# 512-column up-projections: the sixteen passes past w_hi first, then the sixteen past w_lo

## The diff under test

`unit_pair` waits for `w_hi` only, issues all sixteen 512-column passes past w_hi, and then calls `low_pair`, which waits for `w_lo` and issues the sixteen 256-column passes. `low_pair` is the function that was already used for the first units of each phase.

```diff
             def unit_pair(u, banks):
 
 
-                pe.wait_ge(lo_ready, u + 1)
+                pe.wait_ge(hi_ready, u + 1)
                 wh = w_hi[:, u % HIGH, :].rearrange("p (k m) -> p k m", k=DT)
-                wl = w_lo[:, u % LOW, :].rearrange("p (k m) -> p k m", k=DT)
                 for k in range(DT):
                     for m in range(2):
-                        c = slice(m * P, (m + 1) * P)
-                        pe.matmul(banks[:, m, :], wh[:, k, c], a_hl[:, k, :, :].rearrange("p e t -> p (e t)"),
+                        pe.matmul(banks[:, m, :], wh[:, k, m * P:(m + 1) * P], a_hl[:, k, :, :].rearrange("p e t -> p (e t)"),
                                   start=k == 0, stop=False, skip_group_check=True)
-                        mm = pe.matmul(banks[:, m, T:2 * T], wl[:, k, c], a_hi[:, k, :],
-                                       start=False, stop=k == DT - 1, skip_group_check=True)
-                mm.then_inc(unit_done, 1)
+                low_pair(u, banks)
```

## What the kernel has to compute

```python
def conv_ffn(x, w_up, conv_w, conv_b, w_down):
    h = causal_dwconv(x @ w_up, conv_w, conv_b)
    g, u = h[..., :D_FF], h[..., D_FF:]
    return (jax.nn.gelu(g) * u) @ w_down
...
def sq_relu_mlp(h, w_up, w_down):
    u = jnp.matmul(h, w_up)
    return jnp.matmul(jnp.square(jax.nn.relu(u)), w_down)
```

## Where the time went without the edit

| what | before |
|---|---|
| time, median of 3 (range) | 1122.97 us (1122.48 to 1123.53) |
| profiled execution: its time, its span | 1124.0 us, 1122.1 us |
| mean granted TensorE clock | 0.991 |
| PE busy | 1086.4 us, 97% |
| weight loads (PEld) busy | 949.8 us, 85% |
| DVE busy | 757.3 us, 67% |
| ACT busy | 633.9 us, 56% |
| share of PE in the chain that ended last | 78% |

### Profiler output for the unedited kernel

The page is one execution under the profiler, slowest core; times in us unless marked ns, Lnnn a source line. Parts: engine busy times, 40 slices in busy tenths (PEclk is TensorE's granted clock), DMA queues, the critical chain, the costliest instruction groups (busy, mean ns, idle before and its releaser), DMA issues.

```text
span 1122.1 us, 15867 instructions
## 1 busy us (share of the span) xinstructions
PE 1086.4 (97%) x6474; PEld 949.8 (85%) x6474; DVE 757.3 (67%) x883; ACT 633.9 (56%) x848; POOL 127.8 (11%) x131
## 2 busy tenths in 40 slices
PE   9999999999999989999997999999999998999997
PEld 8979888887899788888876888888899878888886
DVE  6877876767776668766767765656675546755554
ACT  7656755656555656665565343435568765443532
POOL 0001332120021164312200000000000000000000
PEclk9999999999999989999999999999999999999999
DMA  9836676553544455555542556464363333655551
GB/s 345 307 123 238 221 253 216 168 183 138 192 152 146 150 207 174 204 185 187 192 146 76 207 192 220 160 216 169 132 225 126 104 113 145 213 183 197 178 187 38
DMA packets 31143, 202.23 MB, mean 180 GB/s; under 512 B 3640, under 2 KB 3808, under 8 KB 8544
## 3 DMA queue, kind: packets, MB, share of 16 engines
q1 hardware_dynamic: 28032, 189.16, 48.0%
q0 software_dynamic: 3040, 12.07, 3.2%
HBM read 200.15 MB, written 2.63 MB: 181 GB/s over the span
## 4 chain that ended last, share of the span: by engine, by line
PE 78%; DVE 11%; ACT 4%; issue 3%; POOL 2%; DMA 1%; SPq 0%; DVEq 0%; ACTq 0%; POOLq 0%
PE wk L621 20%; PE wk L623 10%; PE acc L595 8%; PE acc L597 8%; PE acc L596 8%; PE wk L644 4%; DVE w_lo L296 4%; PE wk L595 3%; PE wk L597 3%; PE wk L596 3%; ACT w_hi L287 2%; PE wk L653 1%; DVE x L1469 1%; DVE region L1663 1%; PE acc L779 1%
## 5 line engine op out<-in xcount | busy, mean ns | idle before, releaser
L296 DVE TENSOR_TENSOR w_lo<-raw,w_hi 128x2048 fp32r<-128x2048 f32 x168 | 384.3, 2292 | 74.6 <-ACT w_hi L287 68.6
L621 PE MATMUL wk<-a_hl,w_hi 128*128 128x512 f32 x1024 | 365.2, 400 | 3.7 <-DVE region L1771 1.9
L287 ACT ACTIVATE w_hi<-raw 128x2048 fp32r<-128x2048 f32 x173 | 329.5, 1907 | 13.2 <-DMA raw<-ws 12.5
L623 PE MATMUL wk<-a_hl,w_lo 128*128 128x256 f32 x1024 | 288.0, 281 | 0.0
L621 PEld LDWEIGHTS wk<-a_hl,w_hi 128*128 128x128 f32 x1024 | 193.1, 189 | 52.5 <-DVE region L1653 3.2
L623 PEld LDWEIGHTS wk<-a_hl,w_lo 128*128 128x128 f32 x1024 | 194.1, 190 | 1.5
L595 PE MATMUL acc<-w_hi,b_hl 128*128 128x512 f32 x432 | 169.4, 392 | 1.3 <-DVE w_lo L296 1.3
L596 PE MATMUL acc<-w_lo,b_hl 128*128 128x512 f32 x432 | 168.5, 390 | 0.0
L597 PE MATMUL acc<-w_hi,b_hl 128*128 128x512 f32 x432 | 168.4, 390 | 0.0
L1363 ACT ACTIVATE region<-wk 128x512 f32<-128x512 f32 x30 | 17.9, 596 | 159.8 <-PE wk L623 156.5
L595 PEld LDWEIGHTS acc<-w_hi,b_hl 128*128 128x128 f32 x432 | 81.1, 188 | 19.6 <-DVE w_lo L296 2.1
(11 more groups left out here) (258 smaller groups left out, 1653.7 us busy)
## 6 DMA issues: line engine op xcount, KB each, us to landing
raw<-ws SPq DMA_DIRECT2D x173, 1024.0 KB, 4.9
gain<-gains POOLq DMA_DIRECT2D x13, 512.0 KB, 4.8
raw<-ws SPq DMA_DIRECT2D x8, 256.0 KB, 6.2
region<-rows SPq DMA_DIRECT2D x1, 1664.0 KB, 9.7
lines_dram<-line_dram POOLq DMA_DIRECT2D x1, 1536.0 KB, 8.7
bias<-gains POOLq DMA_DIRECT2D x3, 512.0 KB, 6.9
region<-xT SPq DMA_DIRECT2D x4, 256.0 KB, 5.0
x<-x_rows SPq DMA_DIRECT2D x1, 1024.0 KB, 7.2
```

The source lines that it names most:

```text
L287: act.activation(w_hi[:, u % HIGH, :], raw[:, u % RAW, :], ACT.Copy).then_inc(hi_ready, 1)
L296: dve.tensor_tensor(w_lo[:, u % LOW, :], raw[:, u % RAW, :], w_hi[:, u % HIGH, :].bitcast(F32), ALU.subtract).then_inc(lo_ready, 1)
L621: pe.matmul(banks[:, m, :], wh[:, k, c], a_hl[:, k, :, :].rearrange("p e t -> p (e t)"), start=k == 0, stop=False, skip_group_check=True)
L623: mm = pe.matmul(banks[:, m, T:2 * T], wl[:, k, c], a_hi[:, k, :], start=False, stop=k == DT - 1, skip_group_check=True)
```

## Measured

Change in run time: -0.46%.

| what | before | after |
|---|---|---|
| time, median (range) | 1123.16 us (1122.43 to 1124.06), 6 runs | 1118.00 us (1115.90 to 1120.66), 6 runs |
| ratio to before, 95% interval | | 0.9954 (0.9938 to 0.9970) |
| profiled execution: its time, its span | 1124.0 us, 1122.1 us | 1115.9 us, 1114.0 us |
| mean granted TensorE clock of it | 0.991 | 0.995 |
| PE busy | 1086.4 us, 97% | 1076.5 us, 97% |

The kernel became 0.46% faster, 5.2 us by the medians (3.4 to 7.0 us by the interval).

The account below looks back on a forecast made before the run. TensorE was taken as the limit where the change acts. Over 1024 pairs the gain was put at 4 to 8 us and taken as 4.5: 1122.97 - 4.5 = 1118.5 us, range 1114.5 to 1124.0 us.

Parts of the forecast that it names:

- the size of a unit's gain: In the 512-column ups on TensorE, a unit kept apart should take 5.58 us against 5.64, about 0.06 us less.
- the amount held back: From the 4 to 8 us on TensorE, 4.5 us was taken, as some might become waits for banks, splits or gating.
- The main cause: In the ups on TensorE, long and short passes kept apart are spaced closer than mixed pairs at 352 ns each.
- No gain from the later wait for w_lo: At the start of a unit of the ups, w_lo is already there, so the later wait has nothing to shorten.
- TensorE sets the end there: TensorE hardly waits in the 512-column ups, so the 4 to 8 us saved lie on the path that sets the end.
- The second reading: Mean pass durations in the ups, 400 against 390 ns long and 281 against 283 short, gave 8 ns a pair net.
- The other side: In the ups, 400 ns stay with the long pass, short ones lose 2 ns: about 1125 us; no separate chance given.

## Afterwards

### Why the prediction held

The forecast was 1118.5 us, 4.5 us under before; the median came out at 1118.0, 5.2 us under before. The cause was forecast rightly; that the number came so close is partly luck, since the size of a unit's gain was too small and the amount held back from it rested on waits that did not show.

**The main cause.** With the sixteen long passes in a row and the sixteen short ones behind them, TensorE starts the same 32 passes of a unit in 5.54 us instead of 5.64 where the unit stands behind down passes, and in 5.57 instead of 5.65 where it stands directly behind another unit. With that order alone and the old wait the kernel took 1117.7 us, against 1123.4 for the kernel before. The cost that went away is that of mixing lengths: where every pass of the unit was 512 columns long, and weights and banks alternated as before, each took 227 ns, the rate of an undisturbed row. Where a long and a short pass alternate, the pair takes 5.64 / 16 = 352 ns; the two in rows of their own take 227 + 119 = 346. 38 units at 0.10 us and 26 at 0.08 us are about 6.0 us, and 5.2 us (3.4 to 7.0) were measured.

**No gain from the later wait for w_lo: held.** The prediction said that w_lo is there before the unit starts. The profile before showed no idle time behind w_lo ahead of these passes. With the waits moved and the order kept the kernel took 1123.3 us, ratio 1.0000.

**TensorE sets the end there, so its time comes back in full: held, nearly.** The trace has four stretches of such units, 19 in each FFN and 13 in each MLP. The second MLP gave 1.3 us in 13 units, the full 0.10 us a unit. The second FFN gave 1.2 us in 19 units, for two reasons: more than half of its units gain only 0.08 us, and its long passes waited 2.1 us for a result bank, against 1.6. That these waits come from the faster TensorE is not shown: with the order alone and the old wait they were 1.5 us in this FFN, and with the short passes one step late, which gained nothing, 2.2 us.

**The size of a unit's gain: too small.** I had said 5.58 us a unit, 0.06 us less, from 229 ns a long pass; it was 5.54, 0.10 us less, with 227 ns. The 229 was read over the first 15 intervals of a row of down passes that followed a short pass, and such a row begins slowly, in the kernel after too:

```profile
998.24 0.40 PE L595 MATMUL acc<-w_hi,b_hl 128*128 128x512 f32 x1
998.47 0.40 PE L596 MATMUL acc<-w_lo,b_hl 128*128 128x512 f32 x1
998.71 0.39 PE L597 MATMUL acc<-w_hi,b_hl 128*128 128x512 f32 x1
...
1003.71 3.79 PE L619 MATMUL wk<-a_hl,w_hi 128*128 128x512 f32 x16
```

The 24 down passes take 1003.71 - 998.24 = 5.47 us. In the run in which every pass of the unit was long, the same 24 take 5.44:

```profile
1079.26 0.39 PE L595 MATMUL acc<-w_hi,b_hl 128*128 128x512 f32 x1
1079.49 0.39 PE L596 MATMUL acc<-w_lo,b_hl 128*128 128x512 f32 x1
1079.71 0.39 PE L597 MATMUL acc<-w_hi,b_hl 128*128 128x512 f32 x1
...
1084.70 0.39 PE L621 MATMUL wk<-a_hl,w_hi 128*128 128x512 f32 x1
```

So a long row behind a row of short passes pays about 27 ns, spread over its first five passes, before it runs at 227. The new order still pays that once behind each unit, and it is why a unit directly behind another takes 5.57 us and not 5.54. A rate should be read from the middle of a row. The second reading, by mean durations (400 against 390 ns, 281 against 283, 8 ns a pair), gave the upper end of 4 to 8 us and was nearer: by starts it is 6 ns a pair. I took 4.5 of 4 to 8, because some of it might turn into new waits. These did not show clearly: the long passes waited 4.3 us for banks in the execution after and 3.7 before, but 3.6 with the new order and the old wait, and 4.0 with only the waits moved.

**The other side** was that the long passes of the ups are slow in themselves, by their operand or their alternating banks, for about 1125 us. It fell: with the same operand and banks they take 390 ns and 227 ns from start to start.

By the Trainium skill, page "TensorE: Matmul & The Clock Gate", section "Back-to-back issue gap", isolated passes are N/2.4 + 2.5 ns apart, 216 ns for 512 columns; the rows here show 227, in fp32r and each with its own weight load. The same section of the Trainium skill gives about 131 ns for passes of 512 columns in a stream of weight loads and matmuls; no row of this kernel comes near that, and the measured 227 decides.

**What stays open.** Why a mix of lengths costs, inside the engine, was not shown. Known are three prices, each a mean: 6 ns for each short pass when long and short alternate, 10 ns for a single short pass between pairs of long ones, 3 ns for a pair of short ones between pairs of long ones (0.02 us over eight). Known too is that the long passes are the slow ones: in the alternating order the next start comes 236 ns behind that of a long pass and 117 ns behind that of a short one, against 227 and 120 in rows. The alternation of weight buffers is excluded as a cause (227 ns a pass with all passes long, 120 ns with all passes short, the weights alternating in both), and so is the return to the same bank (1122.6 us with each short pass one step late and in the other bank). The weight loads, which run beside the passes (188 to 192 ns each in the trace), were not varied.

### What to carry to other kernels

Where TensorE is busy without gaps, the order of its passes is still worth a look: compare the distance from start to start of the same form in mixed and in unmixed stretches, in the middle of a row. Long and short passes should stand in rows, or at least in pairs; two by two already brought 0.08 of the 0.10 us a unit. A change that moves both a wait and an order is judged by the profile's idle time first: a wait with no idle time behind it brought nothing when it moved.

### What the runs showed of the hardware that I had not expected

The same kernel's time moves with the granted clock of the execution. The six runs of the kernel after took 1115.9 and 1116.0 us at a mean clock of 0.995, 1117.7 and 1118.3 at 0.992, 1120.7 at 0.991 and 1119.4 at 0.990. That spread of 4.8 us is nearly as large as the gain itself. Before, the range was 1.6 us. The clock fell in the junctions between stretches, where TensorE waited; two windows of the kernel before (window, us, PE busy and count, granted clock, DMA share, GB/s):

```profile
395.00:400.00 5.00, 1.95 (x9) 0.58 0.00 0
400.00:405.00 5.00, 5.00 (x35) 0.74 0.55 152
```

In the first of them TensorE was busy for 1.95 of 5 us, and the mean of 0.58 says that it stood at 1.2 GHz, the lower of its two levels, for most of the window; in the second it was busy throughout and at 1.2 GHz for about half of it. In the same junction the kernel after shows the low clock in one such window:

```profile
395.00:400.00 5.00, 3.51 (x17) 0.66 0.00 0
400.00:405.00 5.00, 5.00 (x45) 1.00 0.69 273
```

The second window counts 45 matmuls against 35. The better case came more often with the faster orders: a mean clock of 0.995 or more was granted in 6 of the 14 runs with short passes in rows or pairs, and in none of 62 runs of the kernel before and of the orders in which short passes stand alone. By what path the order does that was not shown. It is not where the gain comes from: at an equal mean clock of 0.992 the kernel after and the one with the order alone took 1117.7 to 1119.1 us in four runs, and the kernel before 1122.0 to 1124.1 us in nineteen.
